# Adding the experts' output bias on chip and storing the output once in a layer kernel with 32 experts

**Trace summary.** The page is one execution under the profiler, slowest core; times in us unless marked ns, Lnnn a source line. Parts: engine busy times, 40 slices in busy tenths (PEclk is TensorE's granted clock), DMA queues, the critical chain, the costliest instruction groups (busy, mean ns, idle before and its releaser), DMA issues.

```text
span 1558.2 us, 20021 instructions
## 1 busy us (share of the span) xinstructions
PE 1504.3 (97%) x6831; PEld 1199.5 (77%) x6832; DVE 1295.5 (83%) x1189; ACT 999.8 (64%) x886; POOL 247.5 (16%) x138
## 2 busy tenths in 40 slices
PE   7899988999789999999999999999999999999997
PEld 4478875488668888888888888888888888888886
DVE  2578045654789999999999999999999999999995
ACT  3524244422567777777777677777777777777774
POOL 0024441320350101110000011110001101010001
PEclk9999999999599999999999999999999999999999
DMA  7112221122899999999999999999999999999993
GB/s 269 55 54 88 88 108 54 52 87 84 283 330 370 383 376 368 367 371 367 374 376 380 388 378 376 370 368 366 373 366 382 380 382 378 366 370 364 380 362 133
DMA packets 99685, 458.44 MB, mean 294 GB/s; under 512 B 15692, under 2 KB 18400, under 8 KB 66794
## 3 DMA queue, kind: packets, MB, share of 16 engines
q1 hardware_dynamic: 89034, 439.13, 72.6%
q0 software_dynamic: 10624, 18.95, 5.1%
HBM read 451.82 MB, written 23.51 MB: 305 GB/s over the span
## 4 chain that ended last, share of the span: by engine, by line
PE 68%; DMA 3%; DVE 1%; issue 1%; ACT 0%; POOL 0%; POOLq 0%; ACTq 0%
PE bank L1652 22%; PE bank L1654 21%; PE bank L1653 21%; PE bank L1633 4%; DMA out_y<-hg 2%; DVE wl L1484 1%; PE bank L1640 1%; DMA out_y<-y,slot_tab 1%; DMA xg<-in_w_exp,slot_tab 0%; DVE rows_sb_r L1484 0%; DMA xg<-xn_rows,row_in 0%; ACT wh L1386 0%; POOL out_y L1258 0%; DVE hg L1498 0%; DVE xl L1490 0%
## 5 line engine op out<-in xcount | busy, mean ns | idle before, releaser
L1484 DVE TENSOR_TENSOR wl<-ring,wh 128x2048 fp32r<-128x2048 f32 x256 | 577.8, 2287 | 39.4 <-ACT wh L1386 39.1
L1386 ACT ACTIVATE wh<-ring 128x2048 fp32r<-128x2048 f32 x254 | 479.2, 1915 | 44.1 <-DMA ring<-in_w_exp 34.7
L1652 PE MATMUL bank<-wh,xh 128*128 128x512 f32 x760 | 300.6, 396 | 0.0
L1654 PE MATMUL bank<-wh,xl 128*128 128x512 f32 x760 | 297.2, 391 | 0.0
L1653 PE MATMUL bank<-wl,xh 128*128 128x512 f32 x760 | 296.5, 390 | 0.0
L1484 DVE TENSOR_TENSOR rows_sb_r<-ring,x_sb_r 128x2048 fp32r<-128x2048 f32 x128 | 287.3, 2285 | 0.1
L1386 ACT ACTIVATE x_sb_r<-ring 128x2048 fp32r<-128x2048 f32 x128 | 240.6, 1910 | 12.7 <-DMA ring<-in_w_exp 12.4
L1247 POOL DMA_INDIRECT xg<-xn_rows,slot_tab x29 | 56.9, 1962 | 745.1 <-PE bank L1633 745.1
L1652 PEld LDWEIGHTS bank<-wh,xh 128*128 128x128 f32 x760 | 143.1, 188 | 36.2 <-issue 7.2
L1654 PEld LDWEIGHTS bank<-wh,xl 128*128 128x128 f32 x760 | 143.1, 188 | 30.5
L1653 PEld LDWEIGHTS bank<-wl,xh 128*128 128x128 f32 x760 | 143.2, 188 | 29.1
(11 more groups left out here) (297 smaller groups left out, 2310.8 us busy)
## 6 DMA issues: line engine op xcount, KB each, us to landing
ring<-in_w_exp SPq DMA_DIRECT2D x384, 1024.0 KB, 8.9
ring<-in_w_in SPq DMA_DIRECT2D x6, 2048.0 KB, 8.3
x_sb<-in_x SPq DMA_DIRECT2D x8, 512.0 KB, 4.2
ring<-in_w_out SPq DMA_DIRECT2D x2, 2048.0 KB, 8.2
ring<-in_w_proj_a SPq DMA_DIRECT2D x1, 2048.0 KB, 7.4
ring<-in_w_proj_b SPq DMA_DIRECT2D x1, 2048.0 KB, 7.5
xn_rows<-rows_sb SPq DMA_DIRECT2D x4, 512.0 KB, 4.6
out_y<-x_sb SPq DMA_DIRECT2D x4, 512.0 KB, 13.0
```

What stands on the lines that cost most here:

```text
L1386: act.activation(high(w), ring[:, q, :], ACT.Copy).then_inc(wh_set, 1)
L1484: dve.tensor_tensor(low(w), ring[:, q, :], high(w).bitcast(F32), ALU.subtract).then_inc(wl_set, 1)
L1652: pe.matmul(bank, a_high, high(w)[:, cols], start=start, stop=False)
L1654: return pe.matmul(bank, a_low, high(w)[:, cols], start=False, stop=stop)
```

**Starting point.**

| | before |
|---|---|
| time, median of 3 | 1558.76 us |
| profiled execution, own time | 1560.15 us |
| its span | 1558.2 us |
| mean granted TensorE clock | 0.981 |
| TensorE (PE) busy | 1504.3 us, 97% |
| VectorE (DVE) busy | 1295.5 us, 83% |
| ScalarE (ACT) busy | 999.8 us, 64% |
| DMA moved | 458.44 MB, mean 294 GB/s |

**Reference program.**

```python
# x: 512 x 1024, after the mixers; xt = rms_norm(x)
gates = softmax(top_4(xt @ w_router + b_router))
for e in range(32):                                  # rows of the tokens routed to e
    hb = xt @ w_exp1[e] + b_exp1[e]                  # 1024 -> 2048 ("first layer")
    hg = min(hb[:, :1024], 7); hu = clip(hb[:, 1024:], -7, 7)
    act = (hu + 1) * hg * sigmoid(1.702 * hg)
    y = act @ w_exp2[e] + b_exp2[e]                  # 1024 -> 1024 ("second layer")
    out[token] += gate * y
out += x
```

**Modification.**

`x` is no longer stored by itself. VectorE adds the eight bias tiles from the banks into `x_sb`, and SyncE stores each of its four tiles once, between the last weight loads of turn 0; ScalarE's eight copies and the four accumulating DMAs are gone. ScalarE waits for the stores before it writes units 4 and 5. The last two bias matmuls move behind the first unit of turn 0. In every turn but turn 0 the first layer's bias matmuls move from the head of the layer to the place before unit 2, the first unit's products open the banks (`start`), and each bank waits only for the clip that read it in the turn before. The lines cut from the diff rename the semaphore and add `x_sb` in argument lists.

```diff
@@ build
-        b2_loaded = sem("b2_loaded")
+        b2_loaded_then_stored = sem("b2_loaded_then_stored")
...
@@ -427,9 +427,7 @@
             sp.wait_ge(r_scaled, NT)
             sp.dma_start(rows[:, NT - 1, :], rows_sb[:, NT - 1, :]).then_inc(rows_stored, 16)
             for part in range(3):
-                sp.dma_start(gain2[32 * part:32 * part + 32, :], b_exp2).then_inc(b2_loaded, 16)
-            for t in range(NT):
-                sp.dma_start(out_tiles[:, t, :], x_sb[:, t, :]).then_inc(out_begun, 16)
+                sp.dma_start(gain2[32 * part:32 * part + 32, :], b_exp2).then_inc(b2_loaded_then_stored, 16)
             sp.wait_ge(x_again, 16 * (NT + 1))
             sp.wait_ge(small_loaded, 16 * 11)
 
@@ -1238,7 +1236,9 @@
         gates3 = hg[:, 0:NT * 3 * NE].rearrange("p (t r e) -> p t r e", t=NT, r=3)
         gates_T = al[0:96, 0:4, :].rearrange("p a b -> p (a b)")
         b2_rows = ah[0:96, :, :].rearrange("p a b -> p (a b)")
-        bias_part = [y, hu, sg, hg]
+
+        def output_bank(j):
+            return banks[j if j < 6 else j - 2][:, :]
 
         def token_column(e):
             return slot_tab[:, e, 0:1].bitcast(U32)
@@ -1266,7 +1266,7 @@
         gathered = sem("gathered")
         xT_ready, xh_set, xl_set = sem("xgT_ready"), sem("xh_set"), sem("xl_set")
         bias_landed = sem("bias_landed")
-        b2_ready, b2_copied = sem("gates_then_b2_ready"), sem("b2_copied")
+        b2_ready, b2_added = sem("gates_then_b2_ready"), sem("b2_added")
         b2_high_set, b2_low_set = sem("b2_high_set"), sem("b2_low_set")
         unit_used = sem("unit_used")
         hg_set, hu_set, hgu_set = sem("hg_set"), sem("hu_set"), sem("hgu_set")
@@ -1311,6 +1311,10 @@
             load_bias(0)
             for k in range(RAW, KD):
                 load(0, k, w1_rows(0, k), turn0=True)
+                for t in (2 * (k - RAW), 2 * (k - RAW) + 1):
+                    sp.wait_ge(b2_added, 2 * t + 2)
+                    sp.dma_start(out_tiles[:, t, :], x_sb[:, t, :]
+                                 ).then_inc(b2_loaded_then_stored if t < 2 else out_begun, 16)
             with sp.Fori(1, NE) as e:
                 for k in range(KD):
                     load(e, k, w1_rows(e, k))
@@ -1336,10 +1340,6 @@
                 gather(pool, row_in[:, e:e + 1]).then_inc(gathered, 16)
                 if e == 0:
                     pool.memset(turn_mark[:, :], 0.0).then_inc(gates_then_gather, 1)
-            pool.wait_ge(out_begun, 16 * NT)
-            for t in range(NT):
-                pool.wait_ge(b2_copied, 2 * t + 2)
-                pool.dma_start(out_tiles[:, t, :], bias_part[t][:, :], accum_op=ALU.add).then_inc(primed, 16)
             pool.wait_ge(keys_then_half_rows, 7)
             pool.wait_ge(table_blank, 17)
             for t in range(NT):
@@ -1355,7 +1355,8 @@
             pool.dma_start(slot_tab[:, 0:NE, :].rearrange("p e c -> p (e c)"),
                            slot_rows.rearrange("(p e) c -> p (e c)", p=P)).then_inc(y_free, 16)
             pool.wait_ge(y_free, 16)
-            pool.wait_ge(primed, 16 * (NT + 1))
+            pool.wait_ge(b2_loaded_then_stored, 16 * 5)
+            pool.wait_ge(out_begun, 16 * 2)
             for e in range(1, NE):
                 if e + 2 < NE:
                     pool.wait_ge(xT_ready, e * 2 + 4)
@@ -1402,27 +1403,19 @@
                                    scale=slot_tab[:, bass.ds(e, 1), 1:2].rearrange("p a b -> p (a b)")
                                    ).then_inc(y_set, 1)
 
-            def copy_output_bias(j):
-
-                act.wait_ge(b2_ready, j + 2)
-                act.activation(bias_part[j // 2][:, 512 * (j % 2):512 * (j % 2) + 512], banks[(j + 4) % 6][:, :], ACT.Copy
-                               ).then_inc(b2_copied, 1)
-
-            act.wait_ge(b2_loaded, 16 * 3)
+            act.wait_ge(b2_loaded_then_stored, 16 * 3)
             act.activation(b2_rows, gain2[0:96, :], ACT.Copy).then_inc(b2_high_set, 1)
             split_high(0, 2, True)
             act.wait_ge(b2_ready, 1)
             act.activation(gates_T, banks[6][0:96, :], ACT.Copy).then_inc(b2_high_set, 1)
             split_high(0, 3, True)
-            for j in range(6):
-                copy_output_bias(j)
             for half in range(2):
                 upper_half(xh, half, xT_ready, half + 1, xh_set)
-            for j in range(6, 2 * NT):
-                copy_output_bias(j)
-
-            act.wait_ge(out_begun, 16 * NT)
             for i in range(AHEAD, KD):
+                if i == KEPT:
+                    act.wait_ge(b2_loaded_then_stored, 16 * 5)
+                if i == KEPT + 1:
+                    act.wait_ge(out_begun, 16 * 2)
                 split_high(0, i, True)
             for i in range(2):
                 split_high(1, i)
@@ -1477,6 +1470,12 @@
             def take_slots(e):
                 dve.tensor_scalar(row_in[:, e:e + 1], banks[7][:, 0:1], BIG, None, ALU.add).then_inc(slots_taken, 1)
 
+            def add_output_bias(j):
+
+                dve.wait_ge(b2_ready, j + 2)
+                part = x_sb[:, j // 2, 512 * (j % 2):512 * (j % 2) + 512]
+                dve.tensor_tensor(part, part, output_bank(j), ALU.add).then_inc(b2_added, 1)
+
             def split_low(e, i, turn0=False):
 
                 q, w = slot(i, turn0, RAW), slot(i, turn0, SPLIT)
@@ -1555,13 +1554,20 @@
             dve.wait_ge(slots_then_y_ready, 2)
             take_slots(1)
             dve.wait_ge(gates_then_gather, 3)
-            for i in range(2):
-                split_low(0, i, True)
+            split_low(0, 0, True)
+            for j in range(4):
+                add_output_bias(j)
+            split_low(0, 1, True)
             for half in range(2):
                 lower_half(xl, xh, half, xh_set, half + 1, xl_set)
+            for j in (4, 5):
+                add_output_bias(j)
             dve.wait_ge(rows_stored, 16 * NT)
             for i in range(2, KD):
                 split_low(0, i, True)
+                if i == 2:
+                    for j in (6, 7):
+                        add_output_bias(j)
                 if i == 3:
                     overflow_and_pairs()
                     table_keys()
@@ -1571,7 +1577,6 @@
                     take_slots(2)
             for i in range(2):
                 split_low(1, i)
-            dve.wait_ge(primed, 16 * (NT + 1))
             for half in range(2):
                 lower_half(xl, xh, half, xh_set, half + 3, xl_set)
             clip_gate(0, KD)
@@ -1634,17 +1639,18 @@
                                         src[:, (4 * half + k) * P:(4 * half + k + 1) * P], ident[:, :])
                 last.then_inc(signal, 1)
 
-            def hidden_bias():
-
+            def hidden_bias(e, start):
+
+                pe.wait_ge(bias_landed, e * 64 + 64)
                 for n in range(4):
                     pe.matmul(banks[n][:, :], onesb[32 * n:32 * n + 3, :], bias_now[32 * n:32 * n + 3, :],
-                              start=True, stop=False)
+                              start=start, stop=False)
 
             def output_bias(j):
 
                 if j >= 6:
-                    pe.wait_ge(b2_copied, j - 5)
-                pe.matmul(banks[(j + 4) % 6][:, :], gates_T[:, (j // 2) * P:(j // 2 + 1) * P],
+                    pe.wait_ge(b2_added, j - 1)
+                pe.matmul(output_bank(j), gates_T[:, (j // 2) * P:(j // 2 + 1) * P],
                           b2_rows[:, 512 * (j % 2):512 * (j % 2) + 512], start=True, stop=True).then_inc(b2_ready, 1)
 
             def three_products(bank, a_high, a_low, w, cols, stop, start=False):
@@ -1661,6 +1667,9 @@
                         cols = slice(512 * c, 512 * c + 512)
                         pe.matmul(banks[c][:, :], xh[:, k, :], wh[:, k, cols], start=False, stop=False)
                         pe.matmul(banks[c][:, :], xl[:, k, :], wh[:, k, cols], start=False, stop=False)
+                    if k == 0:
+                        output_bias(6)
+                        output_bias(7)
                 for k in range(n):
                     pe.wait_ge(wl_set, k + 1)
                     for c in range(4):
@@ -1671,8 +1680,8 @@
             def products_h(e, turn0=False):
 
 
-                pe.wait_ge(bias_landed, e * 64 + 64)
-                hidden_bias()
+                if turn0:
+                    hidden_bias(e, True)
                 pe.wait_ge(xl_set, e * 2 + 2)
                 if turn0:
                     first_units(AHEAD)
@@ -1681,6 +1690,7 @@
                         pe.wait_ge(act_set, e)
                         for half in range(2):
                             transpose_half(sg, half, aT_ready)
+                        hidden_bias(e, False)
                     if turn0 and k == 4:
                         slots(2)
                     if turn0 and k == 6:
@@ -1690,8 +1700,10 @@
                         transpose_half(xg, 1, xT_ready)
                     pe.wait_ge(wl_set, number(e, k) + 1)
```

(18 more changed lines are left out.)

**After the run.** Change in run time: +0.53%.

The kernel with the change takes 1567.01 us (median of 8 runs, 1565.54 to 1569.72) against 1558.3 us (8 runs, 1556.45 to 1564.27) for the kernel before. The ratio is 1.0053, 95% interval 1.0043 to 1.0063: slower by about half a per cent, outside the range that was given. The profiled execution took 1565.54 us, its span is 1563.9 us, 5.7 us more than before. It is the fastest of its eight runs, 1.5 us under their median, and the profiled execution of before was 1.9 us over its own, so the traces show less than the 8.7 us between the medians.

A forecast was written before the change was run, and what follows sets the result against it. TensorE, busy 107 of 107 us from 450 us, was taken as the bound. Saving 2.8 us after turn 0, less 2 and 0.5 to 0.8 at its start, was called about 0.5, or 2 with the clock: 1557.5 us, range 1552 to 1563.

The forecast's parts named there:

- no change: Whole kernel: time within 0.5% of the kernel before, chance 0.83; faster by over 0.5% had 0.08, slower 0.09.
- the change acts on two places only, the start and the end of turn 0: Gains lie around turn 0, costs at its start; the later 31 turns run at TensorE's own pace.
- two bias matmuls into TensorE's path: Start of turn 0: two bias matmuls now stand in TensorE's stream, costing 0.5 to 0.8 us.
- VectorE's additions ahead of the low part of the tokens (`xl`): Start of turn 0: four additions of 0.69 us each delay the first product to about 417.6, costing 2 us.
- The first product of turn 1 follows 2.6 us after TensorE's end instead of 5.9: Between turns 0 and 1: no accumulating DMA and banks opened singly save 3.3 us; less idle may spare slow products.
- The bias block is only moved within the turn: Later turns: four bias matmuls only move, no TensorE work removed; in turn 1 the block returns about 0.5 us.
- The sum is a saving of about 0.5 us, or 2 with the clock: Whole kernel: gains of some 2.8 us against costs of 2 and 0.5 to 0.8 us, called near zero.
- The strongest way to slower: Turn 0: last store landing late puts ScalarE's unit 5 about 6 us late, stalling TensorE; about 1567 us; slower: 0.09.
- The spared DMA traffic and copies: The removed 4 MB of DMA traffic and ScalarE's copies were hardly on the path; no saving was given for them.

**Why the prediction was wrong.**

The prediction was 1557.5 us, a range of 1552 to 1563 and "no change"; measured were 1567.01 us, ratio 1.0053.

**The main cause of the measured time is a gather that comes too late.** GpSimd issues it last, behind sixteen small DMA writes that note in memory which token stands in which slot of which expert, and these start only when VectorE has the slot addresses. In turn 1 TensorE waited 7.90 us for the gathered rows of expert 2, and its clock from 480 to 486 us was 0.73 where it had 1.00 before; together, less the 2.9 us by which it had come earlier, it was 7.6 us behind. Moving that one gather from behind the sixteenth write on GpSimd's queue to behind the eighth, and nothing else, brought the kernel from 1.0053 to 0.9995 (0.9984 to 1.0006) of the time before. With the gather left in its place and VectorE's work on the slot addresses moved ahead of the split of unit 2, the ratio was 0.9995 as well.

**The step that failed: that the change acts on two places only, the start and the end of turn 0.** The prediction put four of VectorE's additions and two bias matmuls into TensorE's path, looked at ScalarE's wait for the stores, and stopped there. It did not follow what else stands behind the additions on VectorE, and so put at nothing the delay of the slot addresses, which GpSimd waits for before it issues sixteen writes and then the gather. All eight additions, a wait of 0.9 us among them, make the addresses 5.4 us later. In the kernel before, the gather was issued at 453.4 us, took 7.9 us to land and was needed at 472.9: a slack of 11.6 us. In the changed kernel TensorE came for it 2.9 us earlier, so 8.7 us of slack were left, and 5.4 would still have been free. With the addresses equally late in the kernel before, the ratio was indeed 1.0000. The gather came 15.2 us later and took 1.4 us longer to arrive: 15.2 + 1.4 - 8.7 = 7.9 us, the wait.

**The rest of the lateness is writes that VectorE's splits held up.** The additions used up VectorE's idle time in turn 0 (2.93 us at 427.4 to 430.3 before, none after), and six splits (its subtractions that give the low part of a weight unit) ran without a gap from 428.35 to 441.7 us. GpSimd's second write took 8.53 us instead of 1.02 and ended 0.9 us after the last split; the sixteen together took 40.1 us instead of 30.4. With a pause of 1.96 us put between the splits the second write took 1.00 us, the wait of TensorE fell to 3.93 us and the ratio to 1.0016. So the splits hold the write and a pause releases it. That a row of splits without a pause is enough to hold a write so long is not shown: with the addresses made early six splits ran with only 0.18 us of idle time among them, and the writes that began beside them took 1.90 to 2.66 us.

The Trainium skill's page "SBUF — State Buffer", section "Who interferes with whom", states that a VectorE instruction with two SBUF inputs contends with a GpSimd instruction that reads SBUF. The split has two inputs in SBUF; if issuing an indirect DMA, whose offsets lie in SBUF, counts as such a read, this case agrees: writes of 0.98 us beside an idle VectorE become 1.90 us or more beside the splits.

The other steps, point by point:

- *VectorE's additions ahead of the low part of the tokens (`xl`) move turn 0's first product from 415.57 to 417.6.* It came at 417.63, and it waited for `xl`.
- *The first product of turn 1 follows 2.6 us after TensorE's end instead of 5.9, and some slow products may be spared.* It followed after 2.61 us. The clock stayed full behind it, where before the first nine products ran at the slow one, 0.43 us each instead of 0.23. TensorE was 2.9 us ahead at the transposes of turn 1.
- *The bias block is only moved within the turn and costs nothing there.* A turn took 35.05 us instead of 35.09, 1 us less over 27 turns; with the additions kept and the bias back at the head of the turn it took 35.09 again.
- *The sum is a saving of about 0.5 us, or 2 with the clock.* The terms as written, 2.8 less 2 less 0.5 to 0.8, give 0 to 0.3 us and not 0.5. With the wait for the gather taken out the ratio was 0.9995, a saving of 0.8 us, and the interval includes no difference.
- *The strongest way to slower, ScalarE held back by a late last store, would end at about 1567 us.* The number was met, the mechanism was not, so the agreement is chance: the store let ScalarE start unit 5 at 427.4 us, before the 428 that was forecast, and TensorE did not wait for anything between turn 0's first product and its end at 443.9.
- *The spared DMA traffic and copies were hardly on the path.* This fits: a kernel with all of it spared and the gather in time was no faster than before. No run takes this traffic away by itself.

Doing the additions with the banks and the bias as before gave 1.0046 (1.0031 to 1.0062). The loss thus belongs to the additions' half of the change, and the gain of the other half cannot show as long as the gather sets the time.

Open: why a write gets through between two splits in some places and not in others. With the splits cut in halves the second write sat through six ends and took 8.81 us; elsewhere in the same traces writes pass at each end, one per 2.2 us. And the medians differ by 8.7 us, the two profiled spans by 5.7. The other 3 us lie in the choice of executions (the one profiled after is 1.5 us under its median, the one before 1.9 us over); what in the kernel makes executions differ so is not known.

**What to carry to other kernels.**

When work is added to an engine off the critical path, follow everything that stands behind it in its program order, through the other engines' queues, to the next point where the bounding engine reads the result, and compare the delay with the slack there, not only with the idle time nearby. An idle gap of VectorE may be serving someone: one pause of 2 us let a DMA issue of GpSimd through that had taken 8.5 us. And a gather that the next stage needs belongs ahead of table writes that are needed later: here that one move was worth the whole slowdown.

**What the runs showed of the hardware.**

- An indirect DMA's issue on GpSimd took 0.98 us with VectorE idle or at work on PSUM. It took 1.90 us when it began during a split of two SBUF inputs and got through at that split's end, ending about 0.9 us after it (in the changed kernel one write began at 454.15 and ended at 456.05, and the next split had begun at 455.11). It took up to 8.54 us through four splits without a gap; halving the splits did not shorten it (8.81), a pause did (1.00).
- TensorE idle for 2.61 us behind turn 0 kept the full clock. Behind idle times of 3.88, 3.93, 5.40 and 7.90 us in four traces it ran the next eleven, eleven, nine and ten products at 0.43 us each instead of 0.23; in the last of these the granted clock was 0.73 over the stretch from 480 to 486 us.
